# Residual in device memory with five slots in SBUF, next layer's norm, transposes and V among the output tiles, weights first

## What was changed

The residual is kept in device memory (x1 between the layers) and passes through XR, five tile slots in SBUF; SyncE loads a tile ahead of its output tile and stores it after. Squares, root and XS of layer 1 are made per output tile of layer 0, with the transposes three tiles behind; V of layer 1's tiles 0 to 7 stands between the output tiles 8 to 15, and a tail has the rest. Roots of the mean squares are taken by GpSimd (power -0.5) instead of ScalarE and VectorE; an output tile is one pair of PSUM banks with one square pass and one OT pass over 1024 columns. GREP has two halves. In layer 0 the V weights are the first load, and norm, transposes, V and GA go tile by tile. The ring has 4 slots, its blocks are contiguous in device memory, and the attention's output transposes come four pairs after their block instead of two. YB, YC no longer share memory with VA.

```diff
-NS = 3
+NS = 4
+NX = 5
 SLOT = 4608
...
-    blocks = [(g // 2 + 2, n) for n, g in enumerate(BLOCK_END[:-1])]
+    blocks = [(g // 2 + 4, n) for n, g in enumerate(BLOCK_END[:-1])]
...
+def front_tail():
+
+    order = [("GA", 0, 0), ("GA", 1, 0), ("TR", 13, 0), ("GA", 2, 0), ("TR", 14, 0), ("GA", 3, 0), ("TR", 15, 0)]
+    order += [("GA", c, 1) for c in range(4)]
+    order += [("V", t, 0) for t in range(8, 16)]
+    order += [("GA", c, tb) for tb in (2, 3) for c in range(4)]
+    return order
+
...
+    M.x1_d = nc.dram_tensor("x1", [T, D], F32, kind="Internal").ap()
...
+    M.XR = sb("XR", [128, NX, D], F32)
...
+def x_use(l, t):
+
+    q = 16 * (l + 1) + t
+    return q % NX, q // NX + 1
+
+
+def stored(l, t):
+
+    slot = x_use(l, t)[0]
+    n = sum(1 for q in range(16, 16 * (l + 1) + t + 1) if q % NX == slot)
+    return slot, 16 * n
+
...
+    def transposed(l, t, b):
+        pe.wait_ge(S.xs, 16 * l + t + 1)
+        open_bank(("TR", l, t), b)
+        PT = PS[:, b, :].bitcast(BF16).rearrange("p (k n) -> p k n", k=8)
+        for k in range(8):
+            ins = pe.transpose(out=PT[:, k, :], in_=M.XS[:, t % 2, k * 128:(k + 1) * 128], identity=M.IDENT[:])
+        filled(ins, ("TR", l, t))
+
+    def v_tile(l, t):
+        wait_drained(("TR", l, t))
+        proj_tm(k8(weights(l, "V"), 512), t, ("V", l, t), 4 + t % 2)
+        last_use[(l, "V")] = ("V", l, t)
+
+    def ga_unit(l, c, tb):
+        wait_drained(("TR", l, 4 * tb + 3))
+        proj_fm(k8(weights(l, "GA"), 512), c * 128, tb, ("GA", l, c, tb), c)
+        last_use[(l, "GA")] = ("GA", l, c, tb)
+
+    for t in range(18):
+        if t < 16:
+            transposed(0, t, 6 + t % 2)
+        if t >= 2:
+            v_tile(0, t - 2)
+        if t >= 6:
+            ga_unit(0, (t - 6) % 4, (t - 6) // 4)
+    for c in range(4):
+        ga_unit(0, c, 3)
+
     for l in range(L):
-
-        Wv = None
...
+                    if l == 0 and hf == 1 and c == 0:
+                        transposed(1, 5 + tbl, rr % 8)
+                        rr += 1
...
+                if l == 0 and hf == 1 and c == 0:
+                    transposed(1, 7, rr % 8)
+                    rr += 1
...
+                b0 = 2 * (tl % 2) if l == 0 and hf == 1 else 2 * (tl % 3)
+                key = ("WO", l, t)
+                open_pair(key, b0)
                 for hc in range(2):
-                    b = rr % 8
-                    rr += 1
-                    key = ("WO", l, t, hc)
-                    open_bank(key, b)
                     for k in range(8):
-                        ins = pe.matmul(out=PS[:, b, :], lhsT=M.MG[:, k, tl * 128:(tl + 1) * 128], rhs=Wo[hc][:, k, :],
-                                        start=(k == 0), stop=(k == 7))
-                    filled(ins, key)
-            last_use[(l, f"WO{hf}_0")] = ("WO", l, hf * 8 + 7, 0)
-            last_use[(l, f"WO{hf}_1")] = ("WO", l, hf * 8 + 7, 1)
+                        ins = pe.matmul(out=PS[:, b0 + hc, :], lhsT=M.MG[:, k, tl * 128:(tl + 1) * 128],
+                                        rhs=Wo[hc][:, k, :], start=(k == 0), stop=(k == 7))
+                filled(ins, key)
+                if l == 0 and tl >= 3:
+                    transposed(1, t - 3, 6 + t % 2)
+                if l == 0 and hf == 1:
+                    v_tile(1, tl)
...
+    def squares(l, t):
+
+        if l == 0:
+            slot, n = x_use(-1, t)
+            act.wait_ge(S.xin[slot], 16 * n)
+        else:
+            slot, n = x_use(0, t)
+            act.wait_ge(S.xp, t + 1)
+            act.wait_ge(S.xd, t + 1)
+        junk_free(S.ssx, 16 * l + t + 1)
+        act.activation(out=M.JC[:], in_=M.XR[:, slot, :], func=AF.Square,
+                       accum_out=M.SSX[:, l, t:t + 1]).then_inc(S.ssx, 1)
...
+                b = wait_full(("WO", l, t))
+                junk_free(S.sso, 16 * l + t + 1)
+                act.activation(out=M.JC[:], in_=PS[:, b - 1:b + 1, :].rearrange("p b c -> p (b c)"), func=AF.Square,
+                               accum_out=M.SSO[:, l, t:t + 1]).then_inc(S.sso, 1)
+                if l == 0:
+                    if tl > 0:
+                        squares(1, t - 1)
+                    if tl >= 3:
+                        ht_out(1, t - 3)
+            if l == 0:
+                squares(1, hf * 8 + 7)
...
+    def scaled(l, t):
+
+        slot, n = x_use(l - 1, t)
+        dve.wait_ge(S.rsx, 16 * l + t + 1)
+        if t >= 2:
+            wait_full(("TR", l, t - 2))
+        dve.scalar_tensor_tensor(out=M.XS[:, t % 2, :], in0=M.XR[:, slot, :], scalar=M.RSX[:, l, t:t + 1],
+                                 in1=M.GREP[:, 0, :], op0=ALU.mult, op1=ALU.mult).then_inc(S.xs, 1)
...
+            dve.wait_ge(S.gpost, 16 * (l + 1))
+            if l == 0:
+                dve.wait_ge(S.gpre, 32)
             for tl in range(8):
                 t = hf * 8 + tl
+                b = wait_full(("WO", l, t))
+                dve.wait_ge(S.rso, 16 * l + t + 1)
+                if 16 * l + t > 0:
+                    dve.wait_ge(S.xp, 16 * l + t)
+                    dve.wait_ge(S.xd, 16 * l + t)
+                ins = dve.scalar_tensor_tensor(out=M.OT[:], in0=PS[:, b - 1:b + 1, :].rearrange("p b c -> p (b c)"),
+                                               scalar=M.RSO[:, l, t:t + 1], in1=M.GREP[:, 1, :],
+                                               op0=ALU.mult, op1=ALU.mult)
+                drain(ins, b)
+                wait_drained(("WO", l, t))
+                slot, n = x_use(l, t)
+                dve.wait_ge(S.xin[slot], 16 * n)
+                dve.tensor_tensor(out=M.XR[:, slot, 512:1024], in0=M.XR[:, slot, 512:1024], in1=M.OT[:, 512:1024],
                                   op=ALU.add).then_inc(S.xd, 1)
+                if l == 0:
+                    if tl > 0:
+                        scaled(1, t - 1)
+                    if hf == 1:
+                        if tl == 0:
+                            dve.memset(M.VA[:, :, :, 128:130], 1.0).then_inc(S.ones, 1)
+                        v_out(1, tl)
+            if l == 0:
+                scaled(1, hf * 8 + 7)
+        if l == 0:
+            for kind, a, tb in front_tail():
+                if kind == "V":
+                    v_out(1, a)
...
+    def root_x(l, t):
+        pool.wait_ge(S.ssx, 16 * l + t + 1)
+        pool.tensor_scalar(out=M.MSX[:, l, t:t + 1], in0=M.SSX[:, l, t:t + 1], scalar1=1.0 / D, scalar2=EPS,
+                           op0=ALU.mult, op1=ALU.add).then_inc(S.msx, 1)
+        pool.wait_ge(S.msx, 16 * l + t + 1)
+        pool.tensor_tensor(out=M.RSX[:, l, t:t + 1], in0=M.MSX[:, l, t:t + 1], in1=M.NHALF[:, 0:1],
+                           op=ALU.pow).then_inc(S.rsx, 1)
...
+                root_o(l, t)
+                if l == 0 and tl > 0:
+                    root_x(1, t - 1)
+                wait_drained(("WO", l, t))
+                slot, n = x_use(l, t)
+                pool.wait_ge(S.xin[slot], 16 * n)
+                pool.tensor_tensor(out=M.XR[:, slot, 0:512], in0=M.XR[:, slot, 0:512], in1=M.OT[:, 0:512],
                                    op=ALU.add).then_inc(S.xp, 1)
+            if l == 0:
+                root_x(1, hf * 8 + 7)
...
+    def x_in(l, t):
+        slot, n = x_use(l, t)
+        src = M.x1_d if l == 1 else M.x_d
+        sp.dma_start(out=M.XR[:, slot, :], in_=src[t * 128:(t + 1) * 128, :]).then_inc(S.xin[slot], 16)
+
+    for t in range(NT):
+        if t == 3:
+            s, n = ring_slot(0, "V")
+            sp.wait_ge(S.ring[s], n)
+            sp.dma_start(out=M.VPP[:], in_=M.vec_pp_d).then_inc(S.vpp, 16)
+            sp.dma_start(out=M.LAMV[:].rearrange("p l j d -> p (l j d)"), in_=M.lam_d).then_inc(S.lamv, 16)
+        if t >= NX:
+            sp.wait_ge(S.xs, t - NX + 1)
+        x_in(-1, t)
     sp.dma_start(out=M.RCNT[:], in_=M.rcnt_d).then_inc(S.rcnt, 16)
...
+        for t in range(NX - 1):
+            x_in(l, t)
+        for t in range(NT):
+            dst = M.x1_d if l == 0 else M.y_d
+            sp.wait_ge(S.xp, 16 * l + t + 1)
+            sp.wait_ge(S.xd, 16 * l + t + 1)
+            slot, n = x_use(l, t)
+            sp.dma_start(out=dst[t * 128:(t + 1) * 128, :], in_=M.XR[:, slot, :]).then_inc(S.st[slot], 16)
+            if t + NX - 1 < NT:
+                if t > 0:
+                    s, n = stored(l, t - 1)
+                    sp.wait_ge(S.st[s], n)
+                    if l == 0:
+                        sp.wait_ge(S.xs, 16 + t)
+                x_in(l, t + NX - 1)
+        for t in range(NT - NX - 1, NT):
+            s, n = stored(l, t)
+            sp.wait_ge(S.st[s], n)
+        if l == 0:
+            sp.wait_ge(S.xs, 32)
```

More of the change, by code:

```diff
@@ L137, in build @@
     M.RCNT = sb("RCNT", [128, 4, 16], F32)
-    M.ST = sb("ST", [128, 64], F32)
-    M.ST2 = sb("ST2", [128, 64], F32)
-    M.JL = sb("JL", [128, 2, 64], F32)
+    M.CS = sb("CS", [128, L, 16], F32)
+    M.SSX = sb("SSX", [128, L, 16], F32)
+    M.MSX = sb("MSX", [128, L, 16], F32)
+    M.RSX = sb("RSX", [128, L, 16], F32)
```

(176 more changed lines are left out.)

171 lines of the change are left out of this document (52 added, 119 removed).

## The program it belongs to

```python
def hybrid_layer(x, ...):                       # x: (8, 2048, 1024) f32, two layers
    h = rms_norm(x, pre_g)
    z = h @ w_in                                # 1024 -> 4608
    q, k, v, g_a, p_in, g_b, s_u, s_v, g_c = jnp.split(z, offsets, axis=-1)
    o = diff_attention(q, k, v, lam)            # 4 heads, two maps each, chunk-causal
    y_a = rms_norm(o, subln_g) * (1.0 - lam_init)
    y_b = multi_scale_pool(p_in, pool_w, pool_b, pool_scale)
    y_c = spatial_gating(s_u, s_v, ...)
    ys = stack([y_a, y_b, y_c]) * silu(stack([g_a, g_b, g_c]))
    branch = einsum('bsnw,nwd->bsnd', ys, w_branch)
    gates = sigmoid(h @ w_merge + b_merge)
    out = sum(gates * branch, axis=2) @ w_out
    return x + rms_norm(out, post_g)
```

## Where the time went without the edit

| | before |
|---|---|
| median of 3 runs | 1643.02 us (1639.64 to 1764.27) |
| the profiled execution: its own time | 1637.38 us |
| its span on the slowest core | 1636.3 us |
| granted clock of TensorE, mean of a core | 0.944 to 0.954 |
| busy: PE, DVE, ACT, POOL | 88%, 44%, 43%, 25% |

### Its profile

The page is one execution under the profiler, slowest core; times in us unless marked ns, Lnnn a source line. Parts: engine busy times, 40 slices in busy tenths (PEclk is TensorE's granted clock), DMA queues, the critical chain, the costliest instruction groups (busy, mean ns, idle before and its releaser), DMA issues.

```text
span 1636.3 us, 25995 instructions; the slowest of 8 cores (1620.5 to 1636.3 us)
## 1 busy us (share of the span) xinstructions
PE 1439.1 (88%) x8736; PEld 703.2 (43%) x8736; DVE 712.1 (44%) x1454; ACT 711.7 (43%) x1072; POOL 415.3 (25%) x394
## 2 busy tenths in 40 slices
PE   2898888799897999999828998888998889999997
PEld 1345455444343444444314454544443434444443
DVE  2415454475274224422634045544853732253226
ACT  5336566555452223322362365666454422232223
POOL 0001111233052333333300011111330513333333
PEclk9899999899998999999958998998999989999999
DMA  9321011104212353543240210111041124356342
GB/s 251 59 26 15 1 27 27 27 1 62 39 30 46 71 82 57 88 87 61 47 61 14 27 14 3 26 27 27 1 71 30 33 55 78 64 125 133 74 81 104
DMA packets 43568, 88.06 MB, mean 54 GB/s; under 512 B 2480, under 2 KB 33968, under 8 KB 39344
## 3 DMA queue, kind: packets, MB, share of 16 engines
q0 software_dynamic: 36816, 65.62, 25.0%
q1 hardware_dynamic: 6336, 20.12, 3.5%
q10 hardware_dynamic: 288, 0.66, 0.2%
HBM read 143.62 MB, written 8.39 MB: 93 GB/s over the span
## 4 chain that ended last, share of the span: by engine, by line
PE 66%; DVE 12%; issue 10%; POOL 4%; DMA 4%; ACT 3%; DVEq 1%; SPq 0%; POOLq 0%; ACTq 0%
PE PS L458 19%; PE PS L242 14%; PE PS L468 9%; PE PS L249 7%; PE PS L298 5%; PE PS L353 5%; PE PS L333 3%; DVE OUN L742 2%; DVE T L738 2%; POOL OR L949 2%; POOL ONB L954 2%; DVE OT L879 2%; DMA RING<-w_in_p 1%; DMA RING<-w_c 1%; DVE T L746 1%
## 5 line engine op out<-in xcount | busy, mean ns | idle before, releaser
L458 PE MATMUL PS<-HT,RING 128*128 128x512 bf16 x1536 | 346.9, 383 | 9.1 <-DMA RING<-w_c 4.7
L541 ACT ACTIVATE PTB<-PS 128x1024 bf16<-128x1024 f32 (+1 forms) x320 | 268.2, 893 | 155.8 <-PE PS L333 98.8
L861 DVE TENSOR_TENSOR M<-PS,GT 128x512 f32<-128x512 f32 x192 | 132.5, 691 | 370.8 <-PE PS L468 273.3
L242 PE MATMUL PS<-HT,RING 128*128 128x512 bf16 x1280 | 287.6, 383 | 0.1
L624 ACT ACTIVATE GT<-PS,VPP 128x512 bf16<-128x512 f32 x192 | 131.5, 687 | 348.8 <-PE PS L458 348.8
L458 PEld LDWEIGHTS PS<-HT,RING 128*128 128x128 bf16 x1536 | 151.2, 99 | 194.5 <-issue 16.9
L242 PEld LDWEIGHTS PS<-HT,RING 128*128 128x128 bf16 x1280 | 125.1, 99 | 147.9 <-issue 5.6
L353 PE MATMUL PS<-VA,PTB 128*128 128x130 bf16 x2176 | 160.9, 229 | 0.0
L985 POOL TENSOR_TENSOR M<-M 128x512 f32<-128x512 f32 x64 | 80.6, 1259 | 282.6 <-DVE M L861 282.6
L353 PEld LDWEIGHTS PS<-VA,PTB 128*128 128x128 bf16 x2176 | 132.4, 102 | 45.7 <-issue 43.2
L298 PE MATMUL PS<-HT,RING 128*128 128x512 bf16 x512 | 142.0, 408 | 0.2
(11 more groups left out here) (103 smaller groups left out, 1535.6 us busy)
## 6 DMA issues: line engine op xcount, KB each, us to landing
RING<-w_c POOLq DMA_DIRECT2D x32, 1152.0 KB, 9.6
RING<-w_in_p POOLq DMA_DIRECT2D x14, 1024.0 KB, 10.2
X<-x SPq DMA_DIRECT2D x16, 512.0 KB, 15.1
RING<-w_out_p POOLq DMA_DIRECT2D x8, 1024.0 KB, 9.6
y<-X SPq DMA_DIRECT2D x16, 512.0 KB, 2.8
RING<-w_in_p POOLq DMA_DIRECT2D x8, 512.0 KB, 5.7
GREP<-post_g_rep SPq DMA_DIRECT2D x2, 512.0 KB, 3.5
GREP<-pre_g_rep ACTq DMA_DIRECT2D x1, 512.0 KB, 6.7
```

The lines of the kernel that those rows point to most:

```text
L242: ins = pe.matmul(out=PS[:, b, :], lhsT=W[:, k, col0:col0 + 128], rhs=HT[:, k, tb * 512:(tb + 1) * 512], start=(k == 0), stop=(k == 7))
L458: ins = pe.matmul(out=PS[:, b, :], lhsT=W[:, (n * 8 + k) * 128:(n * 8 + k + 1) * 128], rhs=HT[:, k, tb * 512:(tb + 1) * 512], start=(k == ...
L541: drain(act.activation(out=M.PTB[:, g % 4, :, c0:512], in_=PS[:, b - 1:b + 1, c0:512], func=AF.Exp, scale=0.125), b)
L861: drain(dve.tensor_tensor(out=(M.M0, M.M1, M.M1)[n][:], in0=PS[:, b, :], in1=M.GT[:, n, :], op=ALU.mult), b)
```

## On the chip

The kernel now needs 1.0% less time.

The changed kernel takes 1623.61 us (median of 4 runs, 1622.29 to 1626.3) against 1641.69 us before; the ratio is 0.9896, 95% interval 0.9875 to 0.9917. Some executions, such as the one of 1764.27 us behind that 1641.69 us, ran in a slower state of the chip: medians take them in, ratios and intervals use the fast ones alone. It is faster by 1.0%, not by the 5.8% that 1548 us would have been. The profiled execution of the changed kernel took 1626.3 us, its span is 1625.3 us.

The account below looks back on a forecast made before the run. TensorE, busy 88% of the span, was taken to bound the kernel. 1643 - 46 (attention) - 40 (layer boundary) - 18 (start) + 9 (costs) = 1548 us, between 1518 and 1586.

Parts of the forecast that it names:

- The step that failed: Layer 0's start: TensorE, idle 20 us, would begin near 10 us and stall some 5 us more on loads; 18 us off.
- The start near 10 us: Layer 0's start: one x tile and the V weights suffice for TensorE to begin near 10 us, instead of 20 us idle.
- Attention: Output transposes four pairs after their block instead of two remove TensorE's 51.3 us of waits for ONB; 46 us off.
- Layer boundary: Norm, transposes and V woven into output tiles remove the 27.3 us XS wait, 7.3 us idle and low clock; 40 us off.
- 9 us of costs: Layer 0's output stage: 5 us given back over the first eight tiles, perhaps 4 us for the residual's stores and loads.
- The output tiles: Layer 0's output stage: VectorE needs 4.2 us a tile against TensorE's 3.5; 5 us given back over the first eight tiles.
- The last tile's chain stays as it is: Output stage: the chain of the last tile was taken as unchanged, with no gain or cost put down.
- The strongest way to the other side: Residual's store, load and five slots pace all 32 output tiles at 6 to 7 us, lower clock: 1645 us; within 2%: 0.04.

## Afterwards

### Why the prediction was wrong

The forecast was 1548 us, 95 us less than before; measured were 1623.61 us (ratio 0.9896). The main cause is layer 0's front, which was to become 18 us shorter and became 57.1 us longer (first scores at 176.8 us instead of 119.7). These 75 us are most of the miss. In the profiled executions the other steps missed in both directions and add up to 9 us (boundary 9.7 us better, layer 1's merge and output 13.6 us worse, pooling and gating 4.0 us worse, attention 1.0 us worse).

- **The step that failed: "Afterwards one x tile and the V weights suffice ... it stalls some 5 us more. 18 us off."** This step said that layer 0's front can start at about 10 us and then follows the arriving tiles. It priced the front by what the data need and by the DMA rate, and not by the order in which each engine meets its work. In the new tile-by-tile loop the squares of tile t+1 stand on ScalarE behind the drain of the gate projection (the GA unit) of the same turn, and GA stands on TensorE behind the transposes of tile t. That closes a circle over four engines, 10.3 us a turn, where TensorE needs 3.9 us. With TensorE busy 10.5 to 14.2 of 20 us, its granted clock was 0.57 to 0.83 between 40 and 140 us. With nothing but the squares taken two tiles ahead the kernel took 1587.7 us; with the transposed tile (HT) copied out of PSUM a tile earlier too, 1562.7 us; with the scaled tile (XS) written ahead of the V copy besides, 1545.8 us and first scores at 100.7 us, the clock at 1.00 from 40 us on. These are three orders in two queues, no instruction added or removed, and they make the front 19 us shorter than in the kernel before: the 18 us forecast were there, but locked. That 1545.8 us is so near to 1548 us is in part luck: layer 1's merge and output lost 13.6 us that were not forecast, and the layer boundary gained 9.7 us that were not.
- **The start near 10 us** was also missed: the first transposes began at 19.5 us, since they waited for the identity matrix, which was issued behind the V weights on the same queue and took 17.0 us to land. This mattered little. With both ScalarE orders mended, putting the identity first brought them from 18.5 to 12.9 us, but the first scores moved by 2.5 us only (120.0 to 117.5 us), as VectorE's queue held the next tiles.
- **Attention: 46 us forecast, 45.0 measured** (22.2 and 22.8 us). The wait for GpSimd's ONB fell from 51.3 to 2.8 us. With the transposes put back to two pairs behind their block the wait was 51.3 us again and the kernel took 1659.5 us, 1.4% above the kernel before. This step was right, and it is what kept the change on the faster side.
- **Layer boundary: 40 us forecast, less 9 us of costs; 40.7 us measured net.** The idle stretch of 27.3 us is gone, and TensorE is busy 40.00 and 39.34 us of the 40 us windows from 840 and 880 us (the last two rows below). The weave of norm, transposes and V into the output tiles does what was expected of it, and more. Part of that is that the hollow before was larger than was summed: between 860 and 880 us, which the forecast left out, TensorE was busy 14.15 of 20 us. The rows of the changed kernel have the window, its length, busy us of PE, PEld, DVE, ACT and POOL, the granted clock, the DMA share and GB/s:

```profile
680.00:720.00 40.00, 31.04 (x172) 14.66 (x173) 28.65 (x23) 21.22 (x35) 28.33 (x36) 0.98 0.65 209
...
840.00:880.00 40.00, 40.00 (x211) 19.09 (x210) 32.13 (x29) 20.23 (x33) 22.60 (x35) 0.97 0.52 168
880.00:920.00 40.00, 39.34 (x201) 18.45 (x200) 11.28 (x19) 13.22 (x21) 5.47 (x9) 1.00 0.35 74
```

- **The output tiles: 4.2 us a tile forecast for layer 0's first half, 5.3 us measured.** TensorE stood still for 9.0 us between 680 and 720 us (first row above), where 5 us were put down. In the second half V between the tiles was to cover it, and did: 5.6 us a tile, with TensorE busy throughout.
- **No loss was forecast for layer 1's output tiles; 13.6 us were measured.** The roots moved to GpSimd, whose queue takes them after its 1.78 us addition, so a turn is 4.48 us where it was 3.58. "The last tile's chain stays as it is" was wrong too: from TensorE's last matmul to the end it was 9.7 us and became 14.4 us. With the root taken before the addition layer 1's turns fell to 3.46 us and its part by 12.8 us. Layer 0's part rose by 12.6 us, because there the addition then waited for ScalarE's next square pass, which stood behind squares that wait for the addition before: 6.52 us a turn.
- **The strongest way to the other side** was that the residual's stores and loads pace the output tiles at 6 to 7 us, with a lower clock. Neither came. No compute engine's wait in the output stages ended with a transfer of the residual, so the 4 us put down for them do not show either, and in layer 1, with the root first, the turns went down to 3.46 us with the same stores and loads beside them. The granted clock, mean of a core, was 0.961 to 0.973, against 0.944 to 0.954 before.

### What to carry to other kernels

When a stage is rewritten from groups to single tiles, write down each engine's order for one turn and follow it round: if any instruction for tile t+1 stands behind one that waits for tile t's last step, the turn is the sum of all the steps round that ring, whatever the engines' busy shares. Take what needs only inputs (squares, roots, scaling) one or two tiles ahead of the drains. The sign in a profile is a stretch in which every engine is far from busy, DMA too, and each waits for the next in a ring. Here, from 80 to 140 us, TensorE was busy 11 of 20 us and no other engine more than 5.1. Mending one link uncovers the next, so measure after each. Follow it in every stage that shares the code: taking the root before the addition opened the ring of layer 1's output tiles (4.48 to 3.46 us) and closed one in layer 0's (5.34 to 6.52 us).

### What the runs showed of the hardware

One interplay of VectorE and GpSimd was not expected. When the two halves of the addition start together, VectorE's takes 0.69 us and GpSimd's 1.78 us; before, with GpSimd 0.6 us ahead, they took 1.20 us and 1.27 us (the first row is of the kernel before: min/median/max ns, first and last start). In layer 0's output stage of the changed kernel the writing of XS, 1.28 us alone, starts while GpSimd is still adding:

```profile
L999 POOL TENSOR_TENSOR X<-X,OT x32: 1260/1269/1274, 638.5 to 1631.8; 128x512 f32<-128x512 f32 x32
...
682.82 0.69 DVE L952 TENSOR_TENSOR XR<-XR,OT 128x512 f32<-128x512 f32 x1 [0.17 <-DVE OT L945]
682.85 1.78 POOL L1102 TENSOR_TENSOR XR<-XR,OT 128x512 f32<-128x512 f32 x1 [0.76 <-DVE OT L945]
683.43 2.29 DVE L751 SCALAR_TENSOR_TENSOR XS<-XR,RSX,GREP 128x1024 bf16<-128x1024 f32 x1
684.72 1.05 POOL L1007 TENSOR_SCALAR MSO<-SSO 128x1 f32<-128x1 f32 x1
```

It takes 2.29 us: 683.43 + 2.29 = 685.72 is 1.09 us after GpSimd's end at 684.63, close to its own length. GpSimd's scaling of a mean square (MSO), 0.19 us alone, takes 1.05 us and ends at 685.77 us, just behind XS. So each waits for the other to finish, and the turn of 5.3 us holds about 1 us of this. The Trainium skill, in "SBUF — State Buffer", section "SBUF: two separate sides", says that VectorE and GpSimd share a port pair by an exclusive lock when VectorE reads two SBUF inputs and GpSimd reads SBUF; the durations above agree.

The power on a single column (the roots RSO and RSX) took 0.55 us on GpSimd and the scaling before it 0.19 us; a root is thus 0.9 us of queue time with its handover (1437.38 to 1438.27 us). The kernel before took these roots on ScalarE, with a table load of 1.28 us ahead of the first of each half; the changed kernel's output stages have no such load.
